# Dense work spread over the last pair of a scan, with two output tiles begun inside it

### Which function is being tuned?

```python
def wkv7_scan(state, inputs, reverse):
    def step(S, xs):
        r, w, k, v, a, b = xs
        sa = jnp.einsum('bhvk,bhk->bhv', S, a)
        S = S * w[:, :, None, :] + sa[..., None] * b[:, :, None, :] + v[..., None] * k[:, :, None, :]
        return S, jnp.einsum('bhvk,bhk->bhv', S, r)
    ...

def even_mixer(...):
    al, rl, kl, vl, wdl, adl, gl = split_even(hl @ w_in)
    ac, rc, kc, vc, wdc, adc, gc = split_even(hc @ w_in)
    ...
    ol = (outs_l[0] + outs_l[1]).astype(hl.dtype)
    yl = (jnp.concatenate([multiscale_pool(al, pool_w, pool_scale), ol], -1) * jax.nn.silu(gl)) @ w_out
    ...
    oc = (outs_c[0] + outs_c[1]).astype(hc.dtype)
    yc = (jnp.concatenate([multiscale_pool(ac, pool_w, pool_scale), oc], -1) * jax.nn.silu(gc)) @ w_out
    return yl, yc

# then, for latent and context columns
xl = layer_norm(DEEPNORM_ALPHA * xl + gate_l * yl, ln_g[l], ln_b[l])
```

### What was edited?

In the last pair the planner takes four jobs, gate 6, gate 7 and tiles 0 and 1 of the output projection, and lays them over 86 slots. An output tile has 15 parts there, over the eight pooled channel tiles and the seven pairs that are done; its sixteenth product is issued after the scan, and tiles 2 to 15 follow as before. Gate 7 is handed to ScalarE and VectorE no earlier than slot 29 of the pair, since its target buffer is read by pair 6 until then.

```diff
@@ def scan_plan():
-    for j in range(9):
-        jobs = ([("gate", j - 1)] if j > 0 else []) + ([("raw", 3 * (j + 1) + n) for n in range(3)] if j < 7 else [])
+    for j in range(8):
+        jobs = [("gate", j - 1)] if j > 0 else []
+        jobs += [("raw", 3 * (j + 1) + n) for n in range(3)] if j < 7 else [("gate", 7), ("out", 0), ("out", 1)]
         atoms = []
         for job in jobs:
-            atoms += [(job, count % 2, part) for part in range(16)]
+            atoms += [(job, count % 2, part) for part in range(15 if job[0] == "out" else 16)]
             count += 1
-        room = PERIOD - 3 if j < 7 else 14
+        room = PERIOD - 3 if j < 7 else PERIOD + LAG - 4
...
                 if part == 15:
-                    ended[PERIOD * j + (max(k + 1, LAG + 4) if job[0] == "raw" else k + 1)].append((job, bank))
+                    late = 0 if job == ("gate", j - 1) else LAG + 4
+                    ended[PERIOD * j + max(k + 1, late)].append((job, bank))
...
+            def out_tile(source, layer, w, t, before):
+                return dense((source, t), t % 2, lambda k: Y[:, k, 0:w], w, ("resid", layer * KT + t), before=before)
+
-            def out_project(source, layer, w, sums_kind, n0, ready):
+            def out_project(source, layer, w, sums_kind, n0, ready, begun=()):
 
                 for t in range(KT):
-                    work = dense((source, t), t % 2, lambda k: Y[:, k, 0:w], w, ("resid", layer * KT + t),
-                                 before=(lambda k: pe.wait_ge(*on(*ready(k)))) if t == 0 else None)
+                    work = begun[t] if t < len(begun) else out_tile(source, layer, w, t, (lambda k: pe.wait_ge(*on(*ready(k)))) if t == 0 else None)
                     go(work, KT)
...
+            ev_ready = lambda k: ("pool_out", k) if k < 8 else ("paired", k - 8)
...
                     if part == 0:
...
+                        if job[0] == "out":
+                            works[job] = out_tile("ev_out", 2, TT, job[1], lambda k: pe.wait_ge(*on(*ev_ready(k))))
...
-            out_project("ev_out", 2, TT, 4, 16, lambda k: ("pool_out", k) if k < 8 else ("paired", k - 8))
+            out_project("ev_out", 2, TT, 4, 16, ev_ready, begun=[works["out", t] for t in range(2)])
```

More of the change, by code:

```diff
@@ L918, in pe_program @@
                     if part == 0:
-                        source = ("ev_in", 42 + job[1]) if job[0] == "gate" else ("ev_in", 8 + 8 * (job[1] % 3) + job[1] // 3)
-                        works[job] = dense(source, bank, lambda k: H[:, k, :], TT, ("gated", 40 + job[1]) if job[0] == "gate" else ("raw_ready", job[1]))
+                        if job[0] == "out":
+                            works[job] = out_tile("ev_out", 2, TT, job[1], lambda k: pe.wait_ge(*on(*ev_ready(k))))
+                        elif job[0] == "gate":
+                            works[job] = dense(("ev_in", 42 + job[1]), bank, lambda k: H[:, k, :], TT, ("gated", 40 + job[1]))
+                        else:
+                            works[job] = dense(("ev_in", 8 + 8 * (job[1] % 3) + job[1] // 3), bank, lambda k: H[:, k, :], TT, ("raw_ready", job[1]))
                     go(works[job], 1)
-            out_project("ev_out", 2, TT, 4, 16, lambda k: ("pool_out", k) if k < 8 else ("paired", k - 8))
+            out_project("ev_out", 2, TT, 4, 16, ev_ready, begun=[works["out", t] for t in range(2)])
             def norm_sums(l, w):
```

### What does the profiler show before the change?

One profiled execution on the slowest core, in us unless ns is written; L12 is line 12 of the kernel. 1 busy time (PEld: TensorE's weight loads), 2 busy tenths in 40 slices (PEclk: granted clock), 3 DMA queues, 4 the chain that ended last, 5 costly groups with the idle time before them and its releaser, 6 DMA issues.

```text
span 4030.9 us, 61648 instructions
## 1 busy us (share of the span) xinstructions
PE 3748.4 (93%) x26224; PEld 2153.4 (53%) x26224; DVE 1815.5 (45%) x4251; ACT 784.6 (19%) x1796; POOL 180.8 (4%) x278
## 2 busy tenths in 40 slices
PE   6999999999899999899888999999997899899997
PEld 1445555544356666764335555555555444368886
DVE  1136666421226666218855655565556312324322
ACT  1212222210212222100002322232223100312211
POOL 0000000000000000000001101110111000000000
PEclk8999999999999999899999999999997999999998
DMA  9324454422124555446660101010010122123232
GB/s 374 139 104 178 174 192 178 157 105 73 69 104 167 204 183 187 166 178 242 239 229 24 45 23 35 34 36 32 35 35 23 74 73 73 42 94 115 105 126 84
DMA packets 77326, 478.69 MB, mean 119 GB/s; under 512 B 7168, under 2 KB 16384, under 8 KB 25856
## 3 DMA queue, kind: packets, MB, share of 16 engines
q1 hardware_dynamic: 45792, 332.79, 22.4%
q0 software_dynamic: 21280, 121.64, 8.3%
q10 hardware_dynamic: 9984, 20.32, 1.4%
HBM read 468.43 MB, written 6.29 MB: 118 GB/s over the span
## 4 chain that ended last, share of the span: by engine, by line
PE 85%; DVE 7%; ACT 3%; DMA 3%; issue 2%; ACTq 0%; DVEq 0%
PE ps L484 57%; PE ps L804 9%; PE ps L533 3%; PE ps L547 3%; PE ps L499 2%; DMA X<-w_in 2%; PE ps L540 1%; DVE PR L1638 1%; DMA ring<-w_in 1%; ACT H L1018 1%; PE ps L709 1%; PE ps L686 1%; PE ps L688 1%; PE ps L694 1%; PE ps L818 1%
## 5 line engine op out<-in xcount | busy, mean ns | idle before, releaser
L484 PE MATMUL ps<-H,ring 128*128 128x512 f32 (+1 forms) x4896 | 1938.6, 536 | 61.4 <-ACT H L1018 30.3
L484 PEld LDWEIGHTS ps<-H,ring 128*128 128x128 f32 x4896 | 895.1, 193 | 730.9 <-issue 602.8
L484 PE MATMUL ps<-Y,ring 128*128 128x256 f32 (+1 forms) x2048 | 665.6, 488 | 0.0
L484 PEld LDWEIGHTS ps<-Y,ring 128*128 128x128 f32 x2048 | 391.6, 191 | 272.2 <-issue 245.2
L1510 DVE SCALAR_TENSOR_TENSOR X<-ps,MOD,X 128x256 f32<-128x256 f32 x96 | 43.5, 480 | 576.0 <-PE ps L484 576.0
L804 PEld LDWEIGHTS ps<-X 64*64 64x64 f32 x4864 | 121.2, 136 | 150.8 <-issue 108.7
L804 PE MATMUL ps<-X 64*64 64x64 f32 x4864 | 150.7, 226 | 30.3 <-issue 19.7
L499 PE MATMUL ps<-ring,SC 128*32 128x512 f32 x640 | 96.8, 687 | 40.7 <-DVE SC L1470 20.9
L980 ACT COPY PT<-ps 128x512 f32<-128x512 f32 (+1 forms) x128 | 68.2, 533 | 281.3 <-PE ps L540 281.3
L1359 DVE TENSOR_REDUCE ST<-ps 128x1 f32<-128x512 f32 (+1 forms) x96 | 57.6, 601 | 110.9 <-PE ps L533 109.0
L547 PEld LDWEIGHTS ps<-PT,VA 128*128 128x128 f32 x640 | 85.8, 192 | 28.0 <-issue 25.4
(11 more groups left out here) (336 smaller groups left out, 4398.1 us busy)
## 6 DMA issues: line engine op xcount, KB each, us to landing
ring<-w_in SPq DMA_DIRECT2D x317, 1024.0 KB, 4.8
X<-w_in POOLq DMA_DIRECT2D x80, 1024.0 KB, 5.1
H<-w_in POOLq DMA_DIRECT2D x32, 1024.0 KB, 8.7
X<-ctx_in ACTq DMA_DIRECT2D x2, 2048.0 KB, 30.3
residual_spill<-X ACTq DMA_DIRECT2D x1, 4096.0 KB, 15.5
X<-residual_spill ACTq DMA_DIRECT2D x1, 4096.0 KB, 12.1
X<-x_in ACTq DMA_DIRECT2D x1, 2048.0 KB, 23.9
X<-x_in POOLq DMA_DIRECT2D x1, 2048.0 KB, 9.9
```

The costliest lines, as they stand in the source:

```text
L484: ins = pe.matmul(ps[0:m, bank, 0:w], wt[:, k * P:k * P + m], rhs(k), start=k == 0, stop=k == KT - 1)
```

### How fast was the old version?

| what | value |
|---|---|
| measured time, median of 3 runs | 4030.34 us (4021.39 to 4033.29) |
| profiled execution, its own time | 4032.32 us |
| its span in the profile | 4030.9 us |
| TensorE busy (PE) | 3748.4 us, 93% |
| VectorE busy (DVE) | 1815.5 us, 45% |
| ScalarE busy (ACT) | 784.6 us, 19% |
| mean granted clock of TensorE | 0.964 |
| line L484 on the chain that ended last | 57% of the span |

### What was expected?

Bounds: the small scan products' chain between TensorE, VectorE and ScalarE in the last pair, TensorE alone after it. Gains of 6.3 us and some 9 us against about 10 us of cost: 5 us less, 4025 us, between 4011 and 4038.

### Faster or slower?

The changed kernel takes 4018.78 us (median of 19 runs, 4012.37 to 4028.42), the kernel before 4029.01 us (19 runs, 4016.79 to 4040.78). That is within 0.3%, where 0.7 of the chance had been put, and inside the range of 4011 to 4038 us.

The account below looks back on a forecast made before the run.

Parts of the forecast that it names:

- about 0.3 us a dense product: Middle of the last pair: each added dense product costs about 0.3 us, so some 38 add about 10 us.
- a part may come back: Middle of the last pair: part of the 10 us added may return, as the granted clock there was only 0.79.
- the ends of the pair give some 9 us back: Start and end of the last pair: products leaving give 8 us, with about 1 us of the gate wait.
- Each product that leaves was to give its own 0.86 us: Pair's ends, one direction alone: some 3 products leave the start, some 6 the end; each can delay it by 0.86 us.
- most of the 25.9 us of output work can't be cashed in: After the last pair: 30 projection products, 25.9 us, move out, but the third tile needs a bank freed after the residual's fetch.
- a gain of 6.3 us: After the last pair: the third tile begins at best at 3211.2 instead of near 3217.5, giving 6.3 us.
- some 15 us of idle time: Before the third output tile: TensorE idles some 15 us until the first sums free a bank.
- a microsecond or two sooner: End of the last pair: added dense products against products leaving its ends move it by a microsecond or two.

### Why the forecast time held, and which steps of it missed

The change moved two things into the last pair of the scan: the 16 products of gate 7, which had stood where only the backward direction still ran, and 30 of the 256 products of the output projection. It took 9.3 us off 4029 us (5.6 to 12.5). The forecast was 5 us less, at 4025 us, and its range, 4011 to 4038, held. In what follows the middle of the last pair goes from the forward result of the pair before to that of the last pair, the tail from there to the fetch of the residual, with the backward direction alone, and the rest up to the last addition is the stretch after the pair.

**The main cause of the gain is that gate 7 left the tail, and that the middle took it in for next to nothing.** With gate 7 moved (and gate 6 spread a little wider) and no output product in the pair, the kernel was already 7.7 us faster than before (ratio 0.9981, 0.9970 to 0.9991). The tail was 39.8 us in two traces of the old order and 40.3 in a third, and 35.3 to 35.8 us in all four traces of the new one: 4.4 us between the two profiles. In the kernel before, the 16 products of gate 7 stood in 14 slots of it, and over 20 us there TensorE had no idle time left. In the changed kernel 12 output products stand in it, most of them in every second slot, and fit between the scan's. These are 20 us of both, from 2 us after the last forward result, the kernel before first (busy time of TensorE, of its weight loads, of VectorE, ScalarE and GpSimd, then TensorE's granted clock):

```profile
3155.90:3175.90 20.00, 20.00 (x235) 9.21 (x234) 3.60 (x10) 2.29 (x7) 0.00 (x0) 0.95 0.01 2
```

```profile
3153.78:3173.78 20.00, 15.80 (x252) 8.44 (x252) 5.38 (x15) 2.50 (x8) 0.00 (x0) 1.00 0.01 2
```

That the close packing cost the 4 us is read from these rows; no run spreads the gate's products over the tail. The rest of the 7.7 us isn't pinned to a place by one trace each, since the middle of the pair varies by 7.2 us from one execution of the same code to another.

**Step that missed: "about 0.3 us a dense product", 10 us for the 38 in the middle.** That price came from comparing 1.72 us a slot without dense work with 2.02 with it. With 38 products whose results nothing reads put into the middle of the kernel before, and nothing else touched, the median rose by 2.8 us (ratio 1.0007, 0.9994 to 1.0019), and 10 us or more is outside that interval. Two things were wrong in the comparison. The trace of the kernel before had a quick execution of that stretch, 121.0 us; a second trace of the same code shows 128.1. And without dense work the stretch ran at a low clock: from 36 to 70 us after the forward result of the pair before, the clock was 0.60 and 0.51 in these two traces, and 1.00 in that of the changed kernel. The forecast saw the 0.79 and said that a part may come back; most did. The middle of the changed kernel, 123.8 us, was 2.9 us longer than in the first trace of before and 4.3 us shorter than in the second; with the 38 idle products it was 127.1. The work of VectorE on the projections, which the stretch at 2.02 us a slot also had, isn't the difference: VectorE was busy 58.41 us in its 53 slots and 54.42 in the 51 without, 1.10 and 1.07 us a slot.

**Step that came near in size, though not shown in its parts: the ends of the pair give some 9 us back.** Forecast were 3 us at the start, 5 at the end and 1 for the gate. Measured were 2.3 us at the start (the last write of the pair before came 54.9 us after its forward result, then 52.7) and 4.4 us for end and gate together: 6.7 of 9. Each product that leaves was to give its own 0.86 us. With 4 products fewer than the 16 (where 6 had been forecast) the tail was 4.4 us shorter, which would fit; but with all 16 gone, at a clock of 0.53, it was only 4.0 us shorter. At the start, it isn't shown that the 3 products fewer did it. With gate 6 left as it was and the idle products behind it, which kept the clock at 1.00 instead of 0.60, that stretch took 53.0 us, and in a second trace of the old order 56.3. So the clock may have given most of it.

**Step that held in its mechanism: most of the 25.9 us of output work can't be cashed in, as the third tile must wait for the residual.** Forecast were a gain of 6.3 us and some 15 us of idle time. The idle time is there, 15.57 us in front of the third tile. The gain after the pair is 3.3 us (217.1 to 213.8). The missing 3 us are put down to two terms: VectorE waited 13.85 us for the residual instead of 12.01, and the third tile came slowly out of the idle time, at a granted clock of 0.60 in its first 5 us. With only one tile begun TensorE waited 1.61 us, its clock stayed at 1.00, and the stretch took 211.9 us, less than with two. That the wait for a bank is the obstacle shows when the projection goes round four PSUM banks instead of two: the stretch drops to 195.8 us and the kernel to 0.9947 of the time before. In the kernel before, four banks change nothing there (217.1 us in one trace), since its two tiles after the pair cover the fetch.

So the sum, 5 us, lies just below the measured 5.6 to 12.5, and that it came so near has partly wrong reasons that offset each other: a cost of 10 us that is about 3, a gain of 6.3 us that is 3.3, and one of 9 that is 6.7. With the measured terms it would have been 7 us. Counted from the same point in front of the last pair to the last addition, the two profiles differ by 4.8 us (377.9 to 373.1), but the second trace of the old order has 385.0, so that agreement is luck of the trace. The same holds for the end of the pair, which was to come a microsecond or two sooner: from that point to the fetch it was 160.8 us and is 159.3, but 167.9 in the second trace of the old order.

Left open: what decides whether the stretch without dense work is granted 0.82 or 0.71 in the mean. Nor is it shown why the fetch took longer. In the changed kernel the buffers of the weights that the begun tiles have used up are refilled from 3189.38 on, within the fetch; but in the kernel before with 38 idle products VectorE waited 13.45 us for it as well, with no refill that early.

### What carries over to other kernels?

Before work is moved in front of a wait, ask what frees its output: here PSUM banks were freed only once the residual was back, and one begun tile gave as much as two, while two more banks took 17.9 us off the stretch after the pair. Price dense work for gaps from kernels at the same clock, since a stretch that is sparse in TensorE work may be running at half rate, and filling it can pay for most or all of itself. And look at a second trace of a stretch with a low clock before taking a term of the sum from it.

### What was not expected of the hardware?

- With gate 7 moved and no output product in the pair, the tail has no dense work, and for its first 24 us TensorE was granted half rate, 1.2 GHz (0.50), although it never paused for long. These are the three largest sums of its waits there (engine, line, what it waited for, us in total, times, longest; L808 are the small products of the scan), and the clock of two windows in it:

```profile
PE ps L808 <- issue: 3.0, 4, 0.8
PE ps L808 <- ACT PR L1251: 1.7, 3, 0.6
PE ps L808 <- DVE VA L1828: 1.6, 4, 0.4
```

```profile
3154.00:3166.00 12.00, 7.84 (x192) 6.89 (x194) 2.53 (x6) 1.12 (x3) 0.00 (x0) 0.50 0.01 3
3166.00:3178.00 12.00, 7.92 (x109) 5.62 (x102) 4.29 (x15) 1.65 (x7) 0.00 (x0) 0.50 0.00 0
```

  The longest wait is 0.8 us. In the 50 us ahead of it, in which the clock first fell (1.00 in the 5 us up to 3132.46, 0.52 in the next), none was over 1.5. The page "TensorE: Matmul & The Clock Gate" of the Trainium skill, in "Why this matters for your kernels", ties mid-kernel drops to idle gaps between bursts of products. By that the tail should have kept its rate; the measurement decides: the rate was half with no wait over 0.8 us. With 12 dense products among the small ones the tail was granted 0.94.
- The same code of the middle, 1948 weight loads and products of the kernel before, took 121.0 us in one execution and 128.1 in another, with 0.82 and 0.71 of the clock granted. The stretch is 3% of the kernel, and this difference alone is three quarters of what the change moved (9.3 us).
